# Gate strips of the feed-forward loops on two 64-row halves of the array

**Profile.** How to read it: one execution, slowest core, us unless ns; L and a number is a source line. 1 busy time by engine, 2 the same in 40 slices (tenths; PEclk the granted TensorE clock), 3 DMA queues, 4 the chain that set the end, 5 groups by cost and what they waited for, 6 DMA issues and landing times.

```text
span 2811.2 us, 38627 instructions
## 1 busy us (share of the span) xinstructions
PE 2780.2 (99%) x16394; PEld 2346.5 (83%) x16394; DVE 1761.5 (63%) x1726; ACT 1206.2 (43%) x1070; POOL 83.5 (3%) x138
## 2 busy tenths in 40 slices
PE   8999999999999999999999999999999999999998
PEld 7888888888888888887888888998888888887887
DVE  6767555444556666666446688977666666766445
ACT  4465444433443443433334455544443434333333
POOL 0100000000000000002001100030000000000000
PEclk9999999999999999999999999999999999999999
DMA  7555555566555555555555655500456555655554
GB/s 236 173 170 182 169 173 189 188 194 193 190 184 194 194 192 193 191 191 188 194 194 195 193 178 169 163 3 34 139 187 193 190 192 192 193 193 189 192 192 176
DMA packets 258175, 501.58 MB, mean 178 GB/s; under 512 B 12871, under 2 KB 18322, under 8 KB 257666
## 3 DMA queue, kind: packets, MB, share of 16 engines
q1 hardware_dynamic: 257905, 499.33, 54.3%
q10 hardware_dynamic: 144, 0.39, 0.0%
HBM read 497.13 MB, written 2.10 MB: 178 GB/s over the span
## 4 chain that ended last, share of the span: by engine, by line
PE 93%; DVE 4%; ACT 1%; SPq 1%; issue 1%; DMA 0%; ACTq 0%; DVEq 0%
PE psum L791 23%; PE psum L793 23%; PE psum L792 23%; PE psum L761 9%; PE psum L760 5%; PE psum L1237 2%; DVE weight_lo L2074 1%; ACT weight_hi L1550 1%; PE psum L741 1%; PE psum L744 1%; PE psum L743 1%; DVE ffn_turned L2427 0%; SPq L483 0%; PE psum L695 0%; DMA weight_raw<-in_w_in 0%
## 5 line engine op out<-in xcount | busy, mean ns | idle before, releaser
L2074 DVE TENSOR_TENSOR weight_lo<-weight_raw,weight_hi 128x2048 fp32r<-128x2048 f32 x459 | 1053.0, 2294 | 878.6 <-ACT weight_hi L1550 876.4
L1550 ACT ACTIVATE weight_hi<-weight_raw 128x2048 fp32r<-128x2048 f32 x459 | 879.6, 1916 | 1357.1 <-PE psum L793 1180.7
L791 PE MATMUL psum<-weight_hi,h_both 128*128 128x512 f32 x1856 | 723.1, 390 | 1.0 <-DVE weight_lo L2074 1.0
L793 PE MATMUL psum<-weight_hi,h_both 128*128 128x512 f32 x1856 | 722.2, 389 | 0.0
L792 PE MATMUL psum<-weight_lo,h_both 128*128 128x512 f32 x1856 | 722.1, 389 | 0.0
L761 PE MATMUL psum<-h_both,weight_hi 128*128 128x512 f32 x1264 | 443.1, 394 | 0.0
L791 PEld LDWEIGHTS psum<-weight_hi,h_both 128*128 128x128 f32 x1856 | 348.4, 188 | 73.3 <-DVE weight_lo L2074 1.4
L793 PEld LDWEIGHTS psum<-weight_hi,h_both 128*128 128x128 f32 x1856 | 348.4, 188 | 72.5
L792 PEld LDWEIGHTS psum<-weight_lo,h_both 128*128 128x128 f32 x1856 | 348.4, 188 | 71.9
L760 PE MATMUL psum<-h_both,weight_lo 128*128 128x256 f32 x1264 | 357.1, 283 | 6.9 <-DVE proj L2149 4.1
L761 PEld LDWEIGHTS psum<-h_both,weight_hi 128*128 128x128 f32 x1264 | 236.9, 187 | 54.1
(11 more groups left out here) (544 smaller groups left out, 2267.9 us busy)
## 6 DMA issues: line engine op xcount, KB each, us to landing
weight_raw<-in_w_in SPq DMA_DIRECT2D x143, 1024.0 KB, 5.3
weight_raw<-in_w_ffn_in SPq DMA_DIRECT2D x88, 1024.0 KB, 5.0
weight_raw<-in_w_ffn_out SPq DMA_DIRECT2D x44, 1024.0 KB, 5.0
weight_raw<-in_ffn_w_gate SPq DMA_DIRECT2D x44, 1024.0 KB, 5.2
weight_raw<-in_ffn_w_up SPq DMA_DIRECT2D x44, 1024.0 KB, 5.1
weight_raw<-in_ffn_w_down SPq DMA_DIRECT2D x40, 1024.0 KB, 5.0
weight_raw<-in_w_out SPq DMA_DIRECT2D x32, 1024.0 KB, 5.0
weight_raw<-in_w_branch_rnn SPq DMA_DIRECT2D x8, 1024.0 KB, 5.0
```

The source lines that it names most:

```text
L791: mm(acc[:, t, :], xh[:, c], wh[:, k, :], start=(start and k == 0), stop=False, skip_group_check=True)
L793: last = mm(acc[:, t, :], xl[:, c], wh[:, k, :], start=False, stop=(stop and k == CK - 1), skip_group_check=True)
L1550: A(hi[j % g.hi][:], raw[j % g.ring][:], ACT.Copy).then_inc(hi_ready, 1)
L2074: V.tensor_tensor(lo[r][:], raw[r][:], hi[j % g.hi][:].bitcast(F32), ALU.subtract).then_inc(lo_ready, 1)
```

**Starting point.**

| | us |
|---|---|
| median of 3 runs | 2811.46 |
| lowest, highest | 2809.4, 2812.13 |
| profiled execution | 2812.94 |
| its span, first to last instruction | 2811.2 |
| busy: TensorE matmul | 2780.2 (99%) |
| busy: TensorE weight load | 2346.5 (83%) |
| busy: VectorE | 1761.5 (63%) |
| busy: ScalarE | 1206.2 (43%) |
| busy: GpSimd | 83.5 (3%) |

**Task.**

```python
h2 = rms_norm(x, g_ffn)                                     # first block
gate, up = jnp.split(h2 @ w_ffn_in, 2, axis=-1)
return x + (jax.nn.silu(gate) * up) @ w_ffn_out

h = rms_norm_2(x, ffn_norm_w[l])                            # second block
x = x + (jax.nn.silu(h @ ffn_w_gate[l]) * (h @ ffn_w_up[l])) @ ffn_w_down[l]
```

**Modification.** In bodies 1 to 10 of both loops the gate strip is computed by a new function. It splits the contraction of each 128-row block at row 64: the matmul of rows 0 to 63 goes to pair 0 (banks 0 and 1), that of rows 64 to 127 to pair 2 (banks 4 and 5), by turns, so that there are 48 matmuls in a chunk, each with 64 rows, 128 stationary and 512 moving columns. The two sums must be added: after j = 5 ScalarE copies pair 2 to `act_gate` (`upper_half`), VectorE adds that to pair 0 in PSUM (`half_added`), and the sigmoid moves on ScalarE from j = 5 to j = 6, the taking of the gate on VectorE from j = 5 to j = 7. The semaphore `gate_parts` counts copy and addition. Body 0, the up strips and the down products stay as they are.

```diff
+            def product_row_halves(g, i, j, lhs, start, stop):
+
+                pe.wait_ge(lo_ready, g.chunk(i, j) + 1)
+                wh, wl = hi[j % g.hi], lo[j % g.ring]
+                accs = ((slice(0, 64), token_pair(0)), (slice(64, P), token_pair(2)))
+                for t in range(2):
+                    c = slice(t * P, (t + 1) * P)
+                    for k in range(CK):
+                        xh, xl = lhs(k)
+                        for r, acc in accs:
+                            mm(acc[:, t, :], xh[r, c], wh[r, k, :], start=(start and k == 0), stop=False, skip_group_check=True)
+                        for r, acc in accs:
+                            mm(acc[:, t, :], xh[r, c], wl[r, k, :], start=False, stop=False, skip_group_check=True)
+                        for r, acc in accs:
+                            last = mm(acc[:, t, :], xl[r, c], wh[r, k, :], start=False, stop=(stop and k == CK - 1),
+                                      skip_group_check=True)
+                last.then_inc(chunks_used, 1)
 ...
-                        product_tokens(g, i, 4 * s + c, token_pair(s), lambda k: h_rhs(CK * c + k), c == 0, c == 3)
+                        if first or s:
+                            product_tokens(g, i, 4 * s + c, token_pair(s), lambda k: h_rhs(CK * c + k), c == 0, c == 3)
+                        else:
+                            product_row_halves(g, i, c, lambda k: h_rhs(CK * c + k), c == 0, c == 3)
 ...
             def ffn_sigmoid(g, n, i):
-                act.wait_ge(chunks_used, g.chunk(i, 3) + 1)
                 if isinstance(i, int) and i == 0:
+                    act.wait_ge(chunks_used, g.chunk(i, 3) + 1)
                     act.wait_ge(col_ready, n + 1)
+                else:
+                    act.wait_ge(gate_parts, 2 * (n * (g.bodies - 1) + i))
 ...
+            def upper_half(g, n, i):
+                act.wait_ge(chunks_used, g.chunk(i, 3) + 1)
+                wait(act, ffn_up, n * g.bodies + i)
+                A(act_gate[:], token_pair(2), ACT.Copy).then_inc(gate_parts, 1)
 ...
-                    if j == 5:
+                    first = isinstance(i, int) and i == 0
+                    if j == 5 and not first:
+                        upper_half(g, n, i)
+                    if j == (5 if first else 6):
                         ffn_sigmoid(g, n, i)
 ...
+                def half_added(i):
+                    dve.wait_ge(chunks_used, g.chunk(i, 3) + 1)
+                    dve.wait_ge(gate_parts, 2 * (n * (g.bodies - 1) + i) - 1)
+                    V.tensor_tensor(token_pair(0), token_pair(0), act_gate[:], ALU.add).then_inc(gate_parts, 1)
 ...
-                    if j == 5:
+                    if j == 5 and not first:
+                        half_added(i)
+                    if j == (5 if first else 7):
                         taken(i, 0)
                     if j == 7 and not first:
                         finished(i - 1)
```

More of the change, by code:

```diff
@@ L337, in build @@
         gain_landed, xg_ready, final_scaled = sem("gain_row_landed"), sem("x_gained"), sem("final_scaled")
-        ffn_silu, ffn_up, ffn_turned, rows_read, col_ready = (
-            sem(x) for x in ("ffn_silu", "ffn_up", "ffn_transposed", "rstd_rows_read", "rstd_col_ready"))
+        gate_parts, ffn_up, ffn_turned, rows_read, col_ready = (
+            sem(x) for x in ("gate_parts", "ffn_up", "ffn_transposed", "rstd_rows_read", "rstd_col_ready"))
         y2_parts, y2_hi, y2_made = sem("y2_split"), sem("y2_hi"), sem("y2_made")
@@ L2435, in finished, with up_split @@
                     V.tensor_tensor(fl, Ft[:], fh.bitcast(F32), ALU.subtract).then_inc(ffn_split, 1)
-                return taken, turned, finished
-            def up_split(g, i, taken, turned, finished, j0=0):
+                return taken, half_added, turned, finished
+            def up_split(g, i, taken, half_added, turned, finished, j0=0):
                 first = isinstance(i, int) and i == 0
@@ L2467, in out_ffn @@
                 inverse_root({1: 2, 3: 5}[n_norm], {1: 8, 3: 20}[n_norm], eps, ready=col_ready)
-                taken, turned, finished = ffn(up, n)
-                up_split(up, 0, taken, turned, finished, 4)
+                taken, half_added, turned, finished = ffn(up, n)
+                up_split(up, 0, taken, half_added, turned, finished, 4)
                 with dve.Fori(1, up.bodies) as i:
-                    up_split(up, i, taken, turned, finished)
+                    up_split(up, i, taken, half_added, turned, finished)
                 last = up.bodies - 1
```

**Predicted.** TensorE, busy 99% of the span, was taken to bound the kernel. Pairs 0, passages 8.1 us and other engines 0, added to 2812.9, gave 2821.0; 1.5 us above the median, so 2819.6 us was forecast, range 2803 to 2842.

**Outcome.** Run time stayed within half a per cent, up by 0.31%.

| | before | changed |
|---|---|---|
| median, us (7 runs each) | 2811.46 | 2819.18 |
| lowest to highest | 2809.07 to 2812.77 | 2817.95 to 2821.87 |
| span of the profiled execution | 2811.2 | 2818.9 |

By the medians the changed kernel is 7.7 us slower, 2819.18 us against the 2819.6 forecast. The ratio over all the runs is 1.0031, which is 8.7 us, with a 95% interval of 1.0021 to 1.0041, 5.9 to 11.5 us.

What follows compares the result with a forecast made beforehand.

Steps and rivals of the forecast that it cites:

- Pairs: Gate chunks on TensorE: 1920 pairs of halves at 226.6 ns each, as one full matmul took; 0 us.
- bounds: Limits on the gate pairs' cost: 216 to 237.4 ns a pair, -20.7 to +20.7 us.
- A: Gate pairs: halves hide the fp32r surcharge, 216 ns a pair, -12.6 us in all, 2798.9 us; chance 14%.
- B: Gate pairs: surcharge paid twice or start offsets lost, 229 to 237.4 ns, +12.7 to +28.8 us; chance 18%.
- C: Gate pairs: fp32r halves don't run at once when sustained or lack separate tiles, 435 us more, 3255 us; chance 4%.
- round of L1116: Existing fp32r quarters in four banks: a round read as 0.12 to 0.13 us, against 0.11 to 0.12 for a full matmul.
- Passages: TensorE entering and leaving the half shape in 20 bodies: 0.40 us a body, 8.1 us, bounds 4 to 12.
- bursts of L1089 and L1100: Existing stretches of half and quarter matmuls between full ones, each read as 0.40 us for two passages.
- VectorE and ScalarE: Added copy and addition in 20 bodies, 45 us of engine time, claimed to lie in gaps; cost 0.
- surcharge: What each fp32r matmul with its weight load was said to pay over 216 ns: some 10.8 ns.
- 224 to 229 ns a pair with 0.2 to 0.6 us a body: The forecast's own case for gate pairs and passages, given as 2815 to 2827 us; chance 59%.
- each further tile adds about 4 ns to the span: Skill's rule on concurrent tiles, weighed for the gate pairs: 7.7 us if each pair paid, 2827.3 us.

Runs made afterwards that it cites:

- three by three: Changed kernel, but in each block the three matmuls of the lower half come first, then the three of the upper: 2819.51 us, one run.
- twelve by twelve: Changed kernel, but twelve matmuls of the lower half (four blocks of one token half), then twelve of the upper: 3026.51 us, one run.
- twenty-four by twenty-four: Changed kernel, but all 24 matmuls of a chunk's lower half, then all 24 of the upper: 3151.28 us, one run.

**Why the prediction was right.**

The forecast's sum was the pairs at no cost, 0.40 us for each burst's two passages, and the other engines at nothing. The first and the last stand, and the second holds as the cause but was too small:

- **Pairs.** 226.7 ns a pair in a stretch without passages, the pitch of the earlier trace rows. Neither end of the bounds was near, and rivals A, B and C fall with it. That the round of L1116, four quarters, was no longer than a full matmul holds with quarters through two loops of some 435 us too.
- **Passages.** 0.20 in and 0.20 out, the 0.40 that the bursts of L1089 and L1100 showed. The term was still too small, 8.1 us for 9.9 in the loops of the traces, as it left out the slower matmuls behind each passage, 0.05 us each. The kernel before shows such matmuls after a break of TensorE's stream, without a change of shape. They could have been read there, behind a break at the start of the down products:

```profile
1300.13 0.39 PE L793 MATMUL psum<-weight_hi,ffn_lo 128*128 128x512 f32 x1
1300.66 0.50 PE L791 MATMUL psum<-weight_hi,ffn_hi 128*128 128x512 f32 x1
1301.00 0.40 PE L792 MATMUL psum<-weight_lo,ffn_hi 128*128 128x512 f32 x1
1301.24 0.40 PE L793 MATMUL psum<-weight_hi,ffn_lo 128*128 128x512 f32 x1
...
1302.64 0.39 PE L793 MATMUL psum<-weight_hi,ffn_lo 128*128 128x512 f32 x1
```

  From 1301.00 to 1302.64 are seven matmuls, 234 ns each. How many are slow varies: behind another break of the kernel before, at 1520.84 us, they are two. Why a stream settles so slowly no run here tells.
- **VectorE and ScalarE.** Adding alone costs nothing. The reading of the gaps was not complete: the prediction calls j = 7 the tightest place, with 0.6 us to spare, but at j = 2 VectorE had no idle time at all even before:

```profile
903.07 1.78 DVE L2427 STREAM_TRANSPOSE ffn_turned<-ffn_act_up 32x256 f32<-32x256 f32 x4
904.87 2.29 DVE L2074 TENSOR_TENSOR weight_lo<-weight_raw,weight_hi 128x2048 fp32r<-128x2048 f32 x1
```

  The change puts nothing there, so the forecast did not suffer by it.

That the median rose by 7.7 and not by 9.9 us lies within the interval (5.9 to 11.5 us); the other kernels with 20 bursts stood 8.5, 9.7 and 8.7 us over their kernel before. So 2819.6 met 2819.18 a little by luck: a term short by 1.8 us and a median some 2 us low.

Smaller slips of the working, none of which moves the forecast by more than 0.1 us: the surcharge is 226.6 - 216 = 10.6 ns and not 10.8, so the bounds are 20.4 us and not 20.7; 20 x 0.40 is 8.0, and 8.1 comes from the unrounded 0.403 of L1100; and 224 to 229 ns a pair with 0.2 to 0.6 us a body gives 2810 to 2828 us, not 2815 to 2827.

Of the rules weighed, the one from the Trainium skill, "TensorE: Matmul & The Clock Gate", packing small matmuls, that each further tile adds about 4 ns to the span, may hold for one isolated pack (the pairs do start 3 to 4 ns apart), but in a stream it is not paid: four tiles a round took no longer than two. The same section of the Trainium skill has matmuls start strictly in the program's order. For different row tiles three by three shows otherwise (2819.51 us, where starts in program order were priced at 2969), and the measurement decides. The Trainium skill, "Runtime: NRT & Kernel Launch", Instruction fetch mechanics, gives TensorE room for 2048 instructions, and the trace agrees. The stall that the same section of the Trainium skill expects of a branch to outside two 16 KiB pages didn't come: a body of 960 loads and matmuls was repeated without a fetch between 900 and 1250 us, in 43.99 us.

No version here beats the kernel before. Halves in every strip equal it, and they would still need the adding of the up strips.

**What to carry to other kernels.**

In this kernel, where the contraction fills the array, row tiles give nothing: a pair of halves takes what one full matmul takes, weight loads included. What counts is how often the shape changes; price 0.5 us for a burst, 0.2 us each way and 0.05 us of slower matmuls behind each, and keep bursts few. Where TensorE has no idle time, half a microsecond in each of 20 bodies can be measured, while 45 us of work on engines with gaps can't.

**What the runs showed of the hardware.**

- Matmuls on different row tiles start out of program order. A half may run ahead by three matmuls and their loads: three by three costs nothing (2819.51 us), twelve by twelve 207 us, twenty-four by twenty-four 332 us over the changed kernel.
- Behind a passage or another break of TensorE's stream, two to eleven fp32r matmuls of 512 columns run at 231 to 234 ns on average in place of 226.7.
- A passage between full matmuls and row halves costs 0.20 us and, with the slower matmuls behind it, some 0.25.
- Quarters of 32 rows, four loads for each 512 columns, keep the 227 ns of one full matmul: a body with 96 rounds of them takes 43.99 us, 0.47 more than before, no more than the two passages cost with halves.
